# Reordering the first sixty microseconds of a fused streaming encoder step on one core

## The chip, the cores and the metric

The kernel runs on one core of a Trainium2 chip. The metric is the device time of one execution in microseconds. The median of three runs before the change is 427.3 us (427.24 to 427.64).

## The reference, cut to what matters

One layer of an encoder takes 1024 prompt rows and 8 x 16 sample rows of 1024 features, 1152 rows in all. What concerns the change is its front:

```python
mod = jax.nn.silu(c) @ w_ada + b_ada
shift, scale, gate = jnp.split(mod, 3, axis=-1)
h = (_layer_norm(x) * (1.0 + scale) + shift).astype(x.dtype)
proj = h @ w_in            # q, k, v, attention gate, pool input, pool gate
```

Behind it come rotary attention over a window with sinks, a pooling mixer, gates, an output projection, the residual and a second LayerNorm. All is fp32. Every large product is made of three fp32r products: with each operand split into a high and a low part, high by high, high by low and low by high.

## The kernel before, in words

The rows are cut into three chunks c = 0, 1, 2 of 384; the 1024 features are 8 slices k of 128. TensorE (PE) needs h with features on partitions. So VectorE (DVE) takes statistics of a tile of 128 rows (`x_stats`), GpSimd (POOL) makes the inverse deviation (`inv_std`), ScalarE (ACT) normalises the tile (`normalise`), PE transposes it slice by slice (`x_transpose`, `early_transpose`) into PSUM, and ACT makes the high part of h by scale and shift (`first_high`, `kept_high`, `h_high`). DVE writes the full h into a ring `hx` of five places (`h_full`, `kept_full`), and POOL subtracts to get the low part (`h_low`).

Scale and shift come from the adaptive part, in four pieces a = 0..3. Piece a serves slices 2a and 2a+1: `ada(a)` on PE multiplies by 2 MB of weights, which land in two halves; `evac_ada(a)` on ACT copies the result out; `select(a)` transposes it on PE; `modulation(a)` on DVE makes scale and shift and raises `mod_done`. Only then can h of slices 2a and 2a+1 be made.

The projection is a list of units: a unit is one block of 128 output columns for one chunk, 24 products of 384 columns. Units 0 to 3 are the first two blocks for chunks 0 and 1, and they are worked on together, two slices at a time: `first_products` for slices 0 and 1, then `high_pair(c, a)` and `low_pair(c, a)` for slices 2a and 2a+1. Units 4 and 5, chunk 2 of both blocks, follow, `high_products(4, ...)` with the last transposes between its slices. From unit 6 on each unit is a plain run of 24 products.

All order is written out by hand: each engine has its program and works strictly in its order, and semaphores hold it where an operand isn't ready. A numbered list `LATER` has the slices that are transposed late; `HI_ORDER` and `LOW_ORDER` fix the order in which ACT makes the high parts and POOL the low ones, and `DVE_ORDER` the order of DVE's reads out of PSUM. `xT` and `xT1` keep transposed slices in SBUF until their scale is known. `keep_busy` and `bridge` are products of zeros on PE. SyncE (SP) issues all loads in one order.

Of the kernel before, what the change touches and what calls it, by code (L numbers as in the profile page):

```python
# [160 lines left out]
HI_ORDER += [("p", 2, 0), ("p", 2, 1)] + [("p", c, k) for c in range(2) for k in (6, 7)]  # L161
# [9 lines left out]
DVE_COPIES = (4, 5)  # L171
# [58 lines left out]
def hybrid_step(nc, x_all, consts_d, w_ada, w_in, w_out, w_pool, kcT, vc, kc_tail, vc_tail,  # L230
# [72 lines left out]
    wo_raw = place("wo_raw", [P, RAW, D], at=r_raw)  # L303

# [87 lines left out]
    vte_done = sem("vte_done"); mlo_v = sem("mlo_v"); mlo_p = sem("mlo_p"); r_done = sem("r_done"); g_done = sem("g_done"); wlo_v = sem("wlo_v"); wlo_e = sem("wlo_e"); consts_v = sem("consts_v")  # L392
# [31 lines left out]
    def copied_second(eng, k):  # L424
        m = LATER.index(("e", 1, k))
        if m in DVE_COPIES:
            eng.wait_ge(hx_done, full_count(m))
        else:
            eng.wait_ge(xc1_a, m - DVE_COPIES[-1])
# [12 lines left out]
    with block as block:  # L442
# [3 lines left out]
        def _(sp):  # L446
# [63 lines left out]
            sp.dma_start(sinT[:], sin_d).then_inc(ld_cs, 16)  # L510
            load_w(3)
# [91 lines left out]
        def _(pe):  # L603
# [31 lines left out]
            def x_transpose(*ms):  # L635
                for m in ms:
# [4 lines left out]
                    if 4 <= m < 6:  # L641
                        pe.wait_ge(hx_done, full_count(m - 4))
                    elif m >= 6 and m - 2 in DVE_COPIES or m >= 12:
                        pe.wait_ge(hx_done, full_count(m - 2))
                    elif m >= 8:
                        pe.wait_ge(xc1_a, m - 2 - DVE_COPIES[-1])
# [268 lines left out]
            keep_busy(1)  # L915
# [6 lines left out]
            bridge(4)  # L922
            first_products(0, w_hi)
            first_products(2, w_hi)
            x_transpose(4, 5)
# [13 lines left out]
            ada(2)  # L939
            high_pair(1, 1)  # L940
            select(2)
            low_pair(0, 1)
# [53 lines left out]
        def _(act):  # L996
# [150 lines left out]
            second_copy(6, 7)  # L1147
# [55 lines left out]
        def _(dve):  # L1203
# [42 lines left out]
            def h_full(*ms):  # L1246

                for m in ms:
                    kind, c, k = LATER[m]
                    b = transposed_bank(m)  # L1250
                    dve.wait_ge(xt_done, m + 1)
# [17 lines left out]
                    if m < 2:  # L1269
                        dve.wait_ge(hhi_done, hi_count(LATER[m]))  # L1270
                    dve.tensor_scalar(hx[:, i % HX, 0:pw], b[:, 0:pw], s1T[:, k, 0:1], shT[:, k, 0:1], ALU.mult, ALU.add).then_inc(hx_done, 1)

            def kept_full(*xs_):
                for x in xs_:
# [9 lines left out]
                    dve.tensor_scalar(hx[:, i % HX, :], src, s1T[:, k, 0:1], shT[:, k, 0:1], ALU.mult, ALU.add).then_inc(hxe_v, 1)  # L1284

# [178 lines left out]
            early_copy(1, 3)  # L1464
# [6 lines left out]
            h_full(*DVE_COPIES)  # L1471
# [5 lines left out]
            modulation(2)  # L1477
            kept_full(*KEPT[4:8])
# [271 lines left out]
```

## Time and profile before

| | |
|---|---|
| median of three runs | 427.3 us |
| the profiled execution: its time | 427.56 us |
| the profiled execution: its span | 425.8 us |
| PE busy in the span | 415.2 us (98%) |
| DVE, ACT, POOL busy | 274.3, 132.4, 130.1 us |

The span runs from the first to the last instruction; the execution's own time is 1.76 us longer. A timeline row gives start and length in us, and merges neighbours of one line, so that the length of a merged row is from the first start to the last end; products overlap, so the step from one row's start to the next one's is what the row takes of PE's time. In brackets stands idle time of the engine and what ended it.

### The profile page before, as it was taken

How to read it: one execution, taken by the hardware profiler on the slowest of the kernel's cores; microseconds unless marked ns; L12 is line 12 of the kernel's file. 1: busy time of each engine (PE TensorE's matmuls, PEld its weight loads, DVE VectorE, ACT ScalarE, POOL GpSimd, SP SyncE). 2: the span in 40 equal slices, each digit the busy share in tenths (PEclk: the TensorE clock that was granted, in tenths of full speed). 3: DMA queues.
4: the chain of work that ended last, by engine and by line, in shares of the span. 5: the costliest groups of instructions: out<-in, count | busy, mean ns of one | idle time of the engine just before them, and what ended most of it. 6: DMA issues, size and time to landing. Idle time of an engine off the chain costs nothing.

```text
span 425.8 us, 6742 instructions
## 1 busy us (share of the span) xinstructions
PE 415.2 (98%) x2599; PEld 367.5 (86%) x2599; DVE 274.3 (64%) x548; ACT 132.4 (31%) x317; POOL 130.1 (31%) x103
## 2 busy tenths in 40 slices
PE   8999999999999999999999999999999999999993
PEld 3566898989999999889999999999998888888883
DVE  7679882111147676727756556674697988888875
ACT  3856631122110004424435354362581000000000
POOL 2377841221123221192243222421002333333300
PEclk9999999999999999999999999999999999999997
DMA  8999601526513301202100210101556232222231
GB/s 311 424 414 412 266 2 26 222 45 215 182 52 110 92 8 43 55 8 52 41 16 8 55 51 7 51 8 51 117 167 218 90 107 92 68 89 81 76 141 49
DMA packets 24071, 48.14 MB, mean 113 GB/s; under 512 B 11364, under 2 KB 14884, under 8 KB 22728
## 3 DMA queue, kind: packets, MB, share of 16 engines
q1 hardware_dynamic: 24040, 47.71, 32.9%
q8 instruction: 21, 0.34, 0.3%
q14 instruction: 10, 0.08, 0.1%
HBM read 41.71 MB, written 6.36 MB: 113 GB/s over the span
## 4 chain that ended last, share of the span: by engine, by line
PE 84%; DVE 2%; ACT 1%; POOL 1%; issue 0%; DVEq 0%; POOLq 0%; ACTq 0%
PE proj_ps L769 15%; PE proj_ps L771 15%; PE proj_ps L770 15%; PE proj_ps L899 8%; PE proj_ps L901 8%; PE proj_ps L900 8%; PE s_ps L805 3%; PE s_ps L828 2%; POOL h_lo L1593 1%; PE o_ps L852 1%; PE s_ps L623 1%; PE proj_ps L720 1%; PE proj_ps L707 1%; ACT Pb L1113 1%; PE o_ps L856 1%; PE o_ps L854 1%
## 5 line engine op out<-in xcount | busy, mean ns | idle before, releaser
L769 PE MATMUL proj_ps<-h_hi,w_hi 128*128 128x384 f32 x384 | 131.6, 343 | 0.0
L771 PE MATMUL proj_ps<-h_hi,w_lo 128*128 128x384 f32 x384 | 129.1, 336 | 0.0
L770 PE MATMUL proj_ps<-h_lo,w_hi 128*128 128x384 f32 x384 | 129.0, 336 | 0.0
L1581 POOL TENSOR_TENSOR w_lo<-w_raw,w_hi 128x1024 fp32r<-128x1024 f32 x16 | 40.9, 2559 | 144.7 <-ACT w_hi L1052 144.6
L769 PEld LDWEIGHTS proj_ps<-h_hi,w_hi 128*128 128x128 f32 x384 | 72.3, 188 | 2.1 <-issue 1.1
L770 PEld LDWEIGHTS proj_ps<-h_lo,w_hi 128*128 128x128 f32 x384 | 72.3, 188 | 0.0
L771 PEld LDWEIGHTS proj_ps<-h_hi,w_lo 128*128 128x128 f32 x384 | 72.2, 188 | 0.0
L899 PE MATMUL proj_ps<-wo_hi,m_hi 128*128 128x512 f32 (+1 forms) x152 | 58.7, 386 | 0.0
L900 PE MATMUL proj_ps<-wo_lo,m_hi 128*128 128x512 f32 (+1 forms) x152 | 58.4, 384 | 0.0
L901 PE MATMUL proj_ps<-wo_hi,m_lo 128*128 128x512 f32 (+1 forms) x152 | 58.4, 384 | 0.0
L1331 DVE SCALAR_TENSOR_TENSOR mixed<-th,proj_ps 128x384 f32<-128x384 f32 x24 | 13.3, 553 | 55.2 <-ACT th L1066 55.2
L1573 POOL TENSOR_TENSOR rstd<-veps,mhalf 128x1 f32<-128x1 f32 x18 | 9.9, 552 | 84.7 <-DVE veps L1222 84.7
L901 PEld LDWEIGHTS proj_ps<-wo_hi,m_lo 128*128 128x128 f32 x152 | 28.6, 188 | 6.2
L899 PEld LDWEIGHTS proj_ps<-wo_hi,m_hi 128*128 128x128 f32 x152 | 28.6, 188 | 6.2
L900 PEld LDWEIGHTS proj_ps<-wo_lo,m_hi 128*128 128x128 f32 x152 | 28.6, 188 | 6.1
L1651 POOL TENSOR_TENSOR m_lo<-mixed,m_hi 128x1024 fp32r<-128x1024 f32 x8 | 24.6, 3080 | 19.1 <-ACT m_hi L1126 19.1
L1126 ACT ACTIVATE m_hi<-mixed 128x1024 fp32r<-128x1024 f32 x9 | 9.5, 1059 | 67.0 <-PE proj_ps L901 64.9
L1052 ACT ACTIVATE w_hi<-w_raw 128x1024 fp32r<-128x1024 f32 x18 | 19.1, 1061 | 35.7 <-PE proj_ps L771 33.4
L1113 ACT ACTIVATE Pb<-s_ps,negm 128x192 f32<-128x192 f32 (+3 forms) x72 | 28.3, 410 | 0.0
L1066 ACT ACTIVATE th<-proj_ps 128x384 f32<-128x384 f32 x24 | 11.9, 494 | 49.7 <-PE proj_ps L771 49.5
L1593 POOL TENSOR_TENSOR h_lo<-hx,h_hi 128x384 fp32r<-128x384 f32 (+1 forms) x24 | 25.4, 1087 | 5.0 <-ACT h_hi L1046 2.7
L1558 DVE SCALAR_TENSOR_TENSOR yr<-yr,rstd,lnB 128x1024 f32<-128x1024 f32 (+1 forms) x10 | 25.8, 2591 | 0.3
(201 smaller groups left out, 613.9 us busy)
## 6 DMA issues: line engine op xcount, KB each, us to landing
w_raw<-w_in SPq DMA_DIRECT2D x18, 512.0 KB, 5.4
wada<-w_ada SPq DMA_DIRECT2D x8, 1024.0 KB, 18.6
xs<-x_all SPq DMA_DIRECT2D x9, 512.0 KB, 7.6
xf<-x_all SPq DMA_DIRECT2D x9, 512.0 KB, 4.1
wada_late<-w_ada SPq DMA_DIRECT2D x2, 2048.0 KB, 8.6
y_out<-yr SPq DMA_DIRECT2D x8, 512.0 KB, 2.9
wo_raw<-w_out SPq DMA_DIRECT2D x4, 512.0 KB, 3.4
wo_rest<-w_out SPq DMA_DIRECT2D x4, 512.0 KB, 9.5
```

The source lines that it names most:

```text
L769: pe.matmul(bank[:, 0:CW], w_hi[:, w, k, :], hi, start=(k == 0), stop=False)
L770: pe.matmul(bank[:, 0:CW], w_hi[:, w, k, :], lo, start=False, stop=False)
L771: mm = pe.matmul(bank[:, 0:CW], w_lo[:, w, k, :], hi, start=False, stop=(k == KT - 1))
L899: pe.matmul(o, m_hi[:, t % 2, k, :], wo_hi[:, k, w], start=(k == 0), stop=False)
L900: pe.matmul(o, m_hi[:, t % 2, k, :], wo_lo[:, k, w], start=False, stop=False)
L901: mm = pe.matmul(o, m_lo[:, t % 2, k, :], wo_hi[:, k, w], start=False, stop=(k == KT - 1))
L1052: act.activation(w_hi[:, b % 2], w_raw[:, b % RAW], ACT.Copy).then_inc(whi_done, 1)
L1113: e = act.activation(Pb[:, i % 2, j, 0:nk], src, ACT.Exp, bias=negm[:, i % 2, j:j + 1], scale=SCALE, accum_out=rs[:, i % 2, j:j + 1])
L1558: dve.scalar_tensor_tensor(r[:, w], r[:, w], rstd[:, TILES + t:TILES + t + 1], lnB[:, w], ALU.mult, ALU.add).then_inc(yb_done, 1)
L1581: pool.tensor_tensor(w_lo[:, b % 2], w_raw[:, b % RAW], w_hi[:, b % 2].bitcast(F32), ALU.subtract).then_inc(wlo_done, 1)
L1593: pool.tensor_tensor(h_lo[:, c, k, 0:pw], hx[:, i % HX, 0:pw], h_hi[:, c, k, 0:pw].bitcast(F32), ALU.subtract).then_inc(hlo_p, 1)
L1651: pool.tensor_tensor(m_lo[:, (t + 1) % 2], mixed[:, :, P * (t + 1):P * (t + 2)], m_hi[:, (t + 1) % 2].bitcast(F32), ALU.subtract).then_inc ...
```

## The change

- `LATER[0]` and `LATER[1]`, slices 0 and 1 of chunk 0, are copied by DVE from PSUM to a new SBUF buffer `xT0` (`first_copy`). ACT's `first_high` and DVE's `h_full` read them there. The buffer lies in the last of the four places of `w_raw`, so SP's load of weight block 3 waits for both readers.
- On PE `keep_busy(1)` goes, `x_transpose(4, 5)` moves ahead of the first product, and three of the four products of `bridge` go.
- `ada(2)` and `ada(3)` are cut in two halves each, with a `high_pair` between them; `select(2)` comes behind `low_pair(0, 1)`, `select(3)` behind `low_pair(0, 2)`.
- The first four slices of unit 4, with the last three transposes, come ahead of `low_pair(1, 3)`.
- DVE copies the transposed slices 8 and 9 of `LATER` that ACT copied; ACT's and POOL's orders take slices 6 and 7 of chunk 0 ahead of slices 0 and 1 of chunk 2, and those ahead of slices 6 and 7 of chunk 1; some of ACT's later steps change places.

The order of the two engines that wait or are waited for, at three places. First PE around the fourth adaptive piece, in the kernel before: L623 is `ada`, L656 and L651 `x_transpose`, L707 and L708 `high_pair`, L632 `select`, L720 `low_pair`.

```order
L708 MATMUL proj_ps<-h_hi,w_lo 128x384
L623 MATMUL s_ps<-wada_61,cpad 32x512 x8
L656 MATMUL s_ps<-consts,xs 128x128 x4
L707 MATMUL s_ps<-h_hi,w_hi 128x384
L708 MATMUL s_ps<-h_hi,w_lo 128x384
```

The whole piece comes ahead of `high_pair(1, 2)`, whose remaining products follow here. Behind that pair stood, in the kernel before:

```order
L707 MATMUL proj_ps<-h_hi,w_hi 128x384
L708 MATMUL proj_ps<-h_hi,w_lo 128x384
L632 MATMUL o_ps<-consts,part 128x128 x4
L720 MATMUL proj_ps<-h_lo,w_hi 128x384 x4
L651 MATMUL s_ps<-consts,xs 128x128 x4
L656 MATMUL s_ps<-consts,xs 128x128 x2
```

So `select(3)` had eight products between itself and its `ada`. The same place in the changed kernel, from the end of `high_pair(1, 2)` on; L627 is now `ada`, L636 `select`, L660 and L655 `x_transpose`, L724 `low_pair`, L711 and L712 the high products.

```order
L660 MATMUL s_ps<-consts,xs 128x128 x4
L627 MATMUL s_ps<-wada_61,cpad 32x512 x4
L724 MATMUL proj_ps<-h_lo,w_hi 128x384 x4
L636 MATMUL o_ps<-consts,part 128x128 x4
L724 MATMUL s_ps<-h_lo,w_hi 128x384 x2
L724 MATMUL proj_ps<-h_lo,w_hi 128x384 x2
L655 MATMUL s_ps<-consts,xs 128x128 x4
L660 MATMUL s_ps<-consts,xs 128x128 x2
```

The second half of the piece comes behind `high_pair(1, 2)`, and four products stand between it and `select(3)`. Second, ACT from `evac_ada(3)` on (L1007 `evac_ada`, L999 `normalise`, L1019 and L1014 `h_high`, L1046 `kept_high`), before:

```order
L1007 ACTIVATE part<-s_ps 128x512
L999 ACTIVATE xs<-xs,nmr,rstd 128x1024
L1019 ACTIVATE h_hi<-hx 128x256 x2
L1046 ACTIVATE h_hi<-xT,shT,s1T 128x384 x2
L1046 ACTIVATE h_hi<-xT_75,shT,s1T 128x384 x2
L1014 ACTIVATE h_hi<-hs 128x4x128
```

And in the changed kernel (L1013 `evac_ada`, L1005 `normalise`, L1052 `kept_high`, L1025 and L1020 `h_high`, L1067 `evac_unit`):

```order
L1013 ACTIVATE part<-s_ps 128x512
L1005 ACTIVATE xs<-xs,nmr,rstd 128x1024
L1052 ACTIVATE h_hi<-xT,shT,s1T 128x384 x2
L1025 ACTIVATE h_hi<-hx 128x256 x2
L1052 ACTIVATE h_hi<-xT_75,shT,s1T 128x384 x2
L1020 ACTIVATE h_hi<-hs 128x4x128
L1067 ACTIVATE vT<-proj_ps 128x384
```

The two high parts of chunk 2 (L1025) now stand between those of chunk 0 (out of `xT`) and of chunk 1 (out of `xT_75`, which is `xT1`). Third, PE where unit 4 begins, before (L651 and L656 `x_transpose`, L720 `low_pair(1, 3)`, L707 and L708 `high_products(4, ...)`):

```order
L651 MATMUL s_ps<-consts,xs 128x128 x4
L656 MATMUL s_ps<-consts,xs 128x128 x2
L720 MATMUL s_ps<-h_lo,w_hi 128x384 x2
L720 MATMUL proj_ps<-h_lo,w_hi 128x384 x2
L707 MATMUL proj_ps<-h_hi,w_hi 128x384
L708 MATMUL proj_ps<-h_hi,w_lo 128x384
```

And in the changed kernel, at the last of the first four slices of unit 4 (L660 `x_transpose`, L711 and L712 `high_products(4, ...)`, L724 `low_pair(1, 3)`):

```order
L660 MATMUL s_ps<-consts,xs 128x128 x2
L711 MATMUL proj_ps<-h_hi,w_hi 128x384
L712 MATMUL proj_ps<-h_hi,w_lo 128x384
L724 MATMUL s_ps<-h_lo,w_hi 128x384 x2
L724 MATMUL proj_ps<-h_lo,w_hi 128x384 x2
```

`low_pair(1, 3)` (L724) stands behind the last of the three interleaved transposes; before, it stood ahead of unit 4. The diff, cut to what is spoken of:

```diff
 HI_ORDER = [("p", c, k) for a in range(3) for c in range(2) for k in (2 * a, 2 * a + 1)]
-HI_ORDER += [("p", 2, 0), ("p", 2, 1)] + [("p", c, k) for c in range(2) for k in (6, 7)]
+HI_ORDER += [("p", c, k) for c in (0, 2, 1) for k in ((0, 1) if c == 2 else (6, 7))]
...
-DVE_COPIES = (4, 5)
+DVE_COPIES = (4, 5, 8, 9)
+ACT_COPIES = (6, 7)
...
+    xT0 = place("xT0", [P, 2, CW], at=r_raw + (RAW - 1) * D * 4)
...
             sp.dma_start(sinT[:], sin_d).then_inc(ld_cs, 16)
+            sp.wait_ge(hhi_done, hi_count(("p", 0, 1)))
+            sp.wait_ge(hx_done, full_count(1))
             load_w(3)
...
             early_transpose(0, 1)
-            keep_busy(1)
             ada(0, range(0, 4))
...
             early_transpose(4, 5)
-            bridge(4)
+            x_transpose(4, 5)
+            bridge(1)
             first_products(0, w_hi)
             first_products(2, w_hi)
-            x_transpose(4, 5)
             ada(1, range(0, 4))
...
             high_pair(0, 1)
-            ada(2)
+            ada(2, range(0, 4))
             high_pair(1, 1)
+            ada(2, range(4, KT))
+            low_pair(0, 1)
             select(2)
-            low_pair(0, 1)
             x_transpose(8, 9)
             low_pair(1, 1)
             high_pair(0, 2)
-            ada(3)
+            ada(3, range(0, 4))
+            high_pair(1, 2)
             x_transpose(10, 11)
-            high_pair(1, 2)
+            ada(3, range(4, KT))
+            low_pair(0, 2)
             select(3)
-            low_pair(0, 2)
+            low_pair(1, 2)
             x_transpose(12, 13)
-            low_pair(1, 2)
             high_pair(0, 3)
             high_pair(1, 3)
             x_transpose(14)
             low_pair(0, 3)
             x_transpose(15, 16)
+            high_products(4, range(0, 4), range(17, len(LATER)))
             low_pair(1, 3)
-            high_products(4, range(KT), range(17, len(LATER)))
+            high_products(4, range(4, KT))
...
             kept_high(1, 4, 5)
-            second_copy(8, 9)
             normalise(7)
             evac_ada(3)
             normalise(8)
+            kept_high(0, 6, 7)
             h_high(("p", 2, 0), ("p", 2, 1))
-            kept_high(0, 6, 7)
             kept_high(1, 6, 7)
-            h_high(("s", 2, 0), ("p", 2, 2), ("p", 2, 3))
+            h_high(("s", 2, 0))
             evac_unit(1)
+            h_high(("p", 2, 2), ("p", 2, 3))
             h_high(("s", 2, 1))
+            h_high(("p", 2, 4), ("p", 2, 5))
             evac_unit(3)
-            h_high(*[("p", 2, k) for k in range(4, KT)])
+            h_high(("p", 2, 6), ("p", 2, 7))
...
+            def first_copy(*ms):
+                for m in ms:
+                    dve.wait_ge(xt_done, m + 1)
+                    dve.tensor_copy(xT0[:, m, :], transposed_bank(m)[:, 0:CW]).then_inc(xc0_v, 1)
...
-            early_copy(1, 3)
+            early_copy(1)
+            first_copy(0, 1)
+            early_copy(3)
...
             modulation(2)
+            h_full(*DVE_COPIES[2:4])
             kept_full(*KEPT[4:8])
```

## Rows read from the trace of the kernel before

**Rows 1.** The page, busy time by engine.

```profile
PE 415.2 (98%) x2599; PEld 367.5 (86%) x2599; DVE 274.3 (64%) x548; ACT 132.4 (31%) x317; POOL 130.1 (31%) x103
```

**Rows 2.** Timeline of PE, 31 to 62 us.

```profile
31.84 1.92 PE L623 MATMUL s_ps<-wada,cpad 128*32 128x512 f32 x16
...
35.18 0.60 PE L632 MATMUL o_ps<-consts,part 128*128 128x128 f32 x4
...
37.67 0.34 PE L707 MATMUL proj_ps<-h_hi,w_hi 128*128 128x384 f32 x1
...
42.89 0.60 PE L632 MATMUL o_ps<-consts,part 128*128 128x128 f32 x4
...
45.38 0.34 PE L707 MATMUL proj_ps<-h_hi,w_hi 128*128 128x384 f32 x1
...
48.16 0.38 PE L656 MATMUL s_ps<-consts,xs 128*128 128x128 f32 x2
...
51.06 0.44 PE L720 MATMUL s_ps<-h_lo,w_hi 128*128 128x384 f32 x1 [0.83 <-POOL h_lo L1593]
...
61.14 0.34 PE L769 MATMUL proj_ps<-h_hi,w_hi 128*128 128x384 f32 x1
```

**Rows 3.** Timeline of PE, 14 to 25 us.

```profile
14.18 1.02 PE L736 MATMUL proj_ps<-vnew 128*128 128x512 f32 x2
...
17.12 1.06 PE L623 MATMUL s_ps<-wada,cpad 128*32 128x512 f32 x8
...
20.05 1.06 PE L742 MATMUL s_ps<-vnew 128*128 128x128 f32 x8
...
22.69 0.82 PE L656 MATMUL s_ps<-consts,xs 128*128 128x128 f32 x6
23.44 1.06 PE L623 MATMUL s_ps<-wada,cpad 128*32 128x512 f32 x8
24.44 0.61 PE L681 MATMUL proj_ps<-h_hi,w_lo 128*128 128x384 f32 x2
```

**Rows 4.** The load of piece 0's second half, issued at 4.6 us.

```profile
DMA to landing us min/median/max: 12.4/12.4/12.4
```

**Rows 5.** Timeline of ACT.

```profile
20.30 1.23 ACT L1026 ACTIVATE h_hi<-s_ps,shT,s1T 128x384 fp32r<-128x384 f32 x2
...
33.83 0.60 ACT L1007 ACTIVATE part<-s_ps 128x512 f32<-128x512 f32 x1 [2.11 <-PE s_ps L623]
...
36.47 2.51 ACT L1046 ACTIVATE h_hi<-xT,shT,s1T 128x384 fp32r<-128x384 f32 x4 [0.20 <-DVE s1T L1243]
...
43.43 0.71 ACT L1019 ACTIVATE h_hi<-hx 128x256 fp32r<-128x256 f32 x2
44.17 2.51 ACT L1046 ACTIVATE h_hi<-xT,shT,s1T 128x384 fp32r<-128x384 f32 x4
```

**Rows 6.** Timeline of DVE.

```profile
17.05 0.56 DVE L1289 COPY xT<-proj_ps 128x384 f32<-128x384 f32 x1 [1.70 <-PE proj_ps L665]
...
27.81 0.32 DVE L1240 TENSOR_REDUCE o_ps<-o_ps 128x36 f32<-128x144 f32 x1 [2.43 <-PE o_ps L632]
...
50.07 0.68 DVE L1257 TENSOR_TENSOR hs<-s_ps,s1T 128x512 f32<-128x512 f32 x1
50.79 0.77 DVE L1259 TENSOR_TENSOR hs<-hs,shT 128x512 f32<-128x512 f32 x1
51.48 0.53 DVE L1271 TENSOR_SCALAR hx<-s_ps,s1T,shT 128x256 f32<-128x256 f32 x1
```

**Rows 7.** Line L1284 (`kept_full` on DVE): duration ns min/median/max, first and last start.

```profile
L1284 DVE TENSOR_SCALAR hx<-xT,s1T,shT x12: 470/792/1236, 28.5 to 48.2; 128x384 f32<-128x384 f32 x12
```

**Rows 8.** Timeline of SP's issues.

```profile
24.24 2.75 SPq L459 DMA_DIRECT2D w_raw<-w_in  x1
```

**Rows 9.** PE from 2 to 8 us, the products of zeros at the start.

```profile
2.02 6.30 PE L736 MATMUL proj_ps<-vnew 128*128 128x512 f32 x7 [2.02 <-DVE vnew L1454]
```

**Rows 10.** Busy time by engine in one stretch (PE, PEld, DVE, ACT, POOL), PE's clock, DMA.

```profile
13.00:21.00 8.00, 7.88 (x61) 5.01 (x59) 4.21 (x29) 6.40 (x10) 2.62 (x5) 1.00 1.02 422
```

More of the change, by code:

```diff
@@ L391, in hybrid_step @@
     d_done = sem("d_done"); max_done = sem("max_done"); p_done = sem("p_done"); pt2_done = sem("pt2_done"); mix_done = sem("mix_done")
-    vte_done = sem("vte_done"); mlo_v = sem("mlo_v"); mlo_p = sem("mlo_p"); r_done = sem("r_done"); g_done = sem("g_done"); wlo_v = sem("wlo_v"); wlo_e = sem("wlo_e"); consts_v = sem("consts_v")
+    vte_done = sem("vte_done"); mlo_v = sem("mlo_v"); mlo_p = sem("mlo_p"); r_done = sem("r_done"); g_done = sem("g_done"); wlo_v = sem("wlo_v"); wlo_e = sem("wlo_e"); xc0_v = sem("xc0_v"); consts_v = sem("consts_v")
     wph_done = sem("wph_done"); wpl_done = sem("wpl_done"); dhi_done = sem("dhi_done"); dlo_done = sem("dlo_done")
@@ L428, in copied_second @@
         else:
-            eng.wait_ge(xc1_a, m - DVE_COPIES[-1])
+            eng.wait_ge(xc1_a, ACT_COPIES.index(m) + 1)
     def w_low_done(eng, b):
@@ L641, in x_transpose @@
                     if 4 <= m < 6:
-                        pe.wait_ge(hx_done, full_count(m - 4))
+                        pe.wait_ge(xc0_v, m - 3)
                     elif m >= 6 and m - 2 in DVE_COPIES or m >= 12:
@@ L645, in x_transpose @@
                     elif m >= 8:
-                        pe.wait_ge(xc1_a, m - 2 - DVE_COPIES[-1])
+                        pe.wait_ge(xc1_a, ACT_COPIES.index(m - 2) + 1)
                     if kind == "s":
@@ L1024, in first_high @@
                     act.wait_ge(mod_done, 1)
-                    act.wait_ge(xt_done, m + 1)
-                    act.activation(h_hi[:, c, k, :], transposed_bank(m)[:, 0:CW], ACT.Identity, bias=shT[:, k, 0:1],
+                    act.wait_ge(xc0_v, m + 1)
+                    act.activation(h_hi[:, c, k, :], xT0[:, m, :], ACT.Identity, bias=shT[:, k, 0:1],
                                    scale=s1T[:, k, 0:1]).then_inc(hhi_done, 1)
@@ L1146, in _ @@
             kept_high(1, 2, 3)
-            second_copy(6, 7)
+            second_copy(*ACT_COPIES)
             evac_ada(2)
@@ L1249, in h_full @@
                     kind, c, k = LATER[m]
-                    b = transposed_bank(m)
-                    dve.wait_ge(xt_done, m + 1)
+                    b = xT0[:, m, :] if m < 2 else transposed_bank(m)
+                    if m < 2:
+                        dve.wait_ge(xc0_v, m + 1)
+                    else:
+                        dve.wait_ge(xt_done, m + 1)
                     if kind == "s":
@@ L1268, in h_full @@
                     dve.wait_ge(mod_done, k // 2 + 1)
-                    if m < 2:
-                        dve.wait_ge(hhi_done, hi_count(LATER[m]))
                     dve.tensor_scalar(hx[:, i % HX, 0:pw], b[:, 0:pw], s1T[:, k, 0:1], shT[:, k, 0:1], ALU.mult, ALU.add).then_inc(hx_done, 1)
@@ L1284, in kept_full @@
                     dve.tensor_scalar(hx[:, i % HX, :], src, s1T[:, k, 0:1], shT[:, k, 0:1], ALU.mult, ALU.add).then_inc(hxe_v, 1)
+            def first_copy(*ms):
+                for m in ms:
+                    dve.wait_ge(xt_done, m + 1)
+                    dve.tensor_copy(xT0[:, m, :], transposed_bank(m)[:, 0:CW]).then_inc(xc0_v, 1)
             def early_copy(*es):
@@ L1470, in _ @@
             early_copy(5)
-            h_full(*DVE_COPIES)
+            h_full(*DVE_COPIES[0:2])
             w_low(1)
```

## The prediction

> **What bounds the kernel now.** The page comes first: PE is busy for 415.2 of 425.8 us, and no other engine for more than two thirds of the span [rows 1]. Then PE's timeline: the reader is to see that from its first product to the units it stands still once, for 0.83 us at 51.06, where `low_pair(1, 3)` waits for POOL's last low part of chunk 1, and that unit 6 begins at 61.14 [rows 2]. From there on each unit follows the one before, so the change is worth what it does to that 61.14, one to one. Before it, three chains feed PE: the load, ada, select and modulation of each quarter of the slices; ACT's high parts; POOL's low parts. I walked PE's order through the changed program step by step, with steps taken from the rows: a product 0.174 (sixteen from 45.38 to 48.16 [rows 2]); six transposes with the step into what follows 0.75 (22.69 to 23.44), so 0.11 each; half of an adaptive piece 1.00 (23.44 to 24.44) [rows 3], with about 0.1 more on entry and 0.1 on leaving (an estimate: 0.61 for two products behind it [rows 3], where 0.17 + 0.34 would do).
>
> **1. The product of zeros ahead of ada(0): nothing.** It takes from 14.18 to 15.13 [rows 3]. But the second half of piece 0 lands at 17.0 (issued at 4.6, 12.4 us [rows 4]) and its products start at 17.12 [rows 3]. Without the filler PE waits there instead. The load is the cover.
>
> **2. Transposes ahead of the first product: 0.6 us gained.** The four bridge products take 20.05 to 21.11 [rows 3]. In their place come six transposes, 0.66, and one bridge product, about 0.25: the first product still finds PE free at about 21, where ACT's first high part sets it. The 0.75 us of transposes between the products and ada(1) goes. ACT now reads SBUF: two high parts out of PSUM take 1.23, so 0.6 apart, four out of SBUF 2.51, again 0.6 apart and each some 0.03 longer [rows 5]; I take 0.1 off for that and 0.1 for the step from products into ada. ada(1) starts at 22.87 in place of 23.44.
>
> **3. Copies and waits: nothing.** DVE's two copies lie in its wait of 1.70 before 17.05 [rows 6]; without that cover they would cost about two times 0.5. DVE's two h parts then come from SBUF. Such reads took 470 to 1236 ns, the long ones beside POOL's subtractions [rows 7], so the two may be 0.3 us quicker or 1.2 us later together; behind them DVE has 2.43 us idle before 27.81 [rows 6], which takes either. The Trainium skill has a rule for these lengths (SBUF — State Buffer, section SBUF: two separate sides): DVE in a two-port mode and GpSimd hold a shared pair of ports in turn, and the loser waits for the whole instruction. The trace's spread agrees; by that rule the price would again be POOL's one instruction, inside the idle time. SP's new wait stands ahead of a load that SP only reached at 24.24 [rows 8], behind its earlier issues; the readers are done by about 23. If they weren't, weight block 3 and the small load behind it would land later by as much, and neither is wanted before unit 6 runs.
>
> **4. ada(2) in halves: the 0.6 is lost.** ada(2) begins at 31.27 in place of 31.84 [rows 2]. Its first half ends at 32.27, `high_pair(1, 1)` at 33.76 (8 x 0.174 + 0.1), the second half runs 33.86 to 34.86, `low_pair(0, 1)` ends at 35.66 (4 x 0.174 + 0.1). Only then comes select(2): 35.66 against 35.18 [rows 2]. A piece in halves costs PE about 0.4 more than a whole one: 0.2 in itself (two of 1.06 [rows 3] for one of 1.92 [rows 2]) and 0.2 in steps; and a low pair now stands ahead of the select. From select to the first high part ACT starts took 1.29 (35.18 to 36.47 [rows 2, 5]); so it starts at 36.95, is ready at 37.66, the second at 38.27. PE reaches `high_pair(0, 2)` at 37.46, stands for 0.25 and again for 0.25, and leaves it at 39.4. Before, it ran from 37.67 and ended at 39.05 [rows 2]. PE is now 0.3 late.
>
> **5. ada(3) in halves: modulation 1.4 us late.** First half 39.5 to 40.5, `high_pair(1, 2)` to 42.0, four transposes to 42.4, second half 42.5 to 43.5. ACT's copy takes 0.60 [rows 5], so select(3) starts at 44.3; before, 42.89 [rows 2]. There the eight products of the pair hid the copy and more; now only four do. SP's load of the fifth piece, which waits for ada(3), goes out 2.5 us later, but is wanted only behind unit 7. Nothing hides the late select, since the high parts of slices 6 and 7 hang on it: ACT's first starts at 45.6 in place of 44.17 [rows 5].
>
> **6. ACT's new order: 0.6 us more for chunk 1.** Two high parts of chunk 2, 0.71 (43.43 to 44.14, with overlap 0.62 [rows 5]), now come behind the modulation, between chunk 0's and chunk 1's, where ACT had done them while it waited. Chunk 1's come at 48.1 and 48.7, 2.0 late. PE's slack ahead of them was 0.5 (44.17 + 0.71 against 45.38 [rows 2, 5]) and it has less to do between select(3) and `high_pair(0, 3)`. That pair starts at 46.35 in place of 45.38; `high_pair(1, 3)` ends at 49.8 in place of 48.16 [rows 2]: **1.65 us late.**
>
> **7. Unit 4 ahead of low_pair(1, 3): nothing, net.** The wait of 0.83 [rows 2] goes, since 1.5 us of products and three transposes now cover POOL. Late next is DVE's chain for the samples: product 0.68, sum 0.77, next slice 0.53 [rows 6]. The second transposes between unit 4's slices wait for the first of these, 0.3, the third for the other two, 0.65. Then ACT's copy of unit 3 stands ahead of the last two high parts of chunk 2, and PE has two slices (0.7) in which ACT does a copy (below the 0.60 of the wider one [rows 5]) and a part of 0.3 to 0.4: 0.35 more. With 0.1 for the bank of unit 4 that is 1.4 us of waits. From 48.16 to 61.14 went 12.98 us [rows 2] for 56 products and 14 transposes, 11.3, with some 0.3 of steps: before, too, 1.4 of waits, 0.83 of them at one place. So unit 6 starts at 62.8. Both ends: none of the new waits, 1.4 less; each half as long again, 0.7 more.
>
> **The sum**: 0 - 0.6 + 0.9 (steps 4: from 0.6 early to 0.3 late) + 1.35 (5 and 6) + 0 = +1.65 us of 425.8, a span of 427.45. The profiled execution's own time is 1.76 above its span and 0.26 above the median; carried to the median, 427.3 + 1.65 = **428.9 us**. About 0.2% (0.85 us) is what a measurement can tell from no change. With the ends of steps 3 and 7 this case's own range is 428.0 to 429.9.
>
> **The rivals.** *The late waits vanish.* If DVE and ACT run ahead behind `high_pair(1, 3)`, the 1.4 of step 7 doesn't come, and the time is 427.3 + 0.25 = 427.6: no change. For it: DVE waits less on POOL's ring, as the last low parts are no longer rushed. Against it: the sample chain starts only when PE's transposes of that place are done, and they are late by the same 1.65.
>
> *Faster: the selects are not late.* Should modulation of slices 4 to 7 be ready before PE wants it, in spite of select's place, PE keeps the 0.6, saves the 0.83 and pays only the 0.2 of each cut: 0.6 + 0.83 - 0.4 = 1.0 gained, 426.3. It decides at one point: select(3) must start by about 43.4, half a us past its 42.89, which is the slack of step 6. For it: other parts of the trace show slack that I may have booked twice. Against it: of the 13.0 us between 31.27 and 44.3 all but 0.5 is PE's own work in its written order, for which no wait need be assumed.
>
> *The clock falls.* With the filler gone, PE stands for about 0.3 and 0.8 us before 17.1, and has transposes to 21. At the start seven products of zeros ran at 0.88 each (6.30 for seven [rows 9]), against 0.47 at 14.18 [rows 3]: half speed at the start, so the filler had a purpose. That start lost 7 x 0.41 = 2.9 us. If PE fell back to 1.2 GHz and lost as much again, up to 2.9 us would come on top, 431.8. Against it: from 13 to 21 us PE's clock was 1.00 of full, 2.4 GHz [rows 10], and the wait of 0.83 at 51.06 was followed by products at full pace. The Trainium skill (TensorE: Matmul & The Clock Gate, Part 1: The HAM clock gate) has the clock fall to half after an idle stretch and come back after sustained work; no run here shows such a fall in mid-kernel.
>
> **How the numbers follow.** The forecast 0.68; the vanished waits (or anything else that ends within 0.85 us of the old time) 0.19; faster 0.09; the clock 0.04. Faster by over 0.2%: the third case, 0.09. Within: the second, 0.19 (and a little of the forecast's lower edge, 0.02). Slower: 0.70. The range reaches from 426.8, which leaves most of the faster case out, to 430.2, which leaves out the clock: 0.13 and some of the tails, 0.06.
>
> **What would show it.** In PE's timeline after: ada(1) at 22.9; select(2) at about 35.7 and select(3) at about 44.3, each the row to look at first; `high_pair(0, 3)` held by ACT; no wait on POOL in `low_pair(1, 3)`, but waits on DVE between the slices of unit 4 and one on ACT before its slice 6; unit 6 at 62.8. The forecast is wrong if select(3) starts before 43.4, if PE's products between 17 and 23 us run at half pace, or if the time up to unit 6 is as said but the rest of the span, 364.7 us before, is not.

## The result, and the profile after

The changed kernel takes 429.3 us in the median of five runs (429.12 to 429.87), the kernel before 427.43 in its five: ratio 1.0047, with an interval of 1.0032 to 1.0062. It is slower, by 1.9 us; forecast were 428.9 and +1.65. The profiled execution took 429.87 us with a span of 427.9.

Where the 2.1 us of span lie is told by the stretches up to unit 6 and from it on. Busy time by engine (PE, PEld, DVE, ACT, POOL), PE's clock and DMA, first before:

```profile
0.00:61.14 61.14, 58.04 (x324) 41.14 (x325) 48.64 (x128) 35.10 (x53) 34.61 (x47) 1.00 0.79 318
61.14:425.80 364.66, 357.19 (x2276) 326.38 (x2275) 225.64 (x421) 97.30 (x264) 95.52 (x56) 0.99 0.25 79
```

And after:

```profile
0.00:63.27 63.27, 58.60 (x317) 39.65 (x318) 51.95 (x132) 33.84 (x51) 34.63 (x47) 1.00 0.77 307
63.27:427.90 364.63, 357.25 (x2276) 326.45 (x2275) 225.52 (x421) 97.30 (x264) 95.50 (x56) 0.99 0.25 79
```

The last 364.6 us are the same. Unit 6 begins 2.13 us later, and PE's clock is full in both first stretches. PE's timeline after, the rows that answer to [rows 2, 3]:

```profile
14.41 1.06 PE L627 MATMUL s_ps<-wada,cpad 128*32 128x512 f32 x8 [0.53 <-DMA wada<-w_ada]
...
16.91 1.07 PE L627 MATMUL s_ps<-wada,cpad 128*32 128x512 f32 x8 [0.62 <-DMA wada<-w_ada]
...
22.65 1.06 PE L627 MATMUL s_ps<-wada,cpad 128*32 128x512 f32 x8
...
31.04 1.06 PE L627 MATMUL s_ps<-wada,cpad 128*32 128x512 f32 x8
...
33.64 1.06 PE L627 MATMUL s_ps<-wada,cpad 128*32 128x512 f32 x8
...
35.46 0.63 PE L636 MATMUL o_ps<-consts,part 128*128 128x128 f32 x4
...
42.41 1.07 PE L627 MATMUL s_ps<-wada,cpad 128*32 128x512 f32 x8
...
44.21 0.65 PE L636 MATMUL o_ps<-consts,part 128*128 128x128 f32 x4
...
46.30 0.44 PE L711 MATMUL proj_ps<-h_hi,w_hi 128*128 128x384 f32 x1
...
48.12 0.44 PE L711 MATMUL s_ps<-h_hi,w_hi 128*128 128x384 f32 x1
...
49.87 0.38 PE L660 MATMUL s_ps<-consts,xs 128*128 128x128 f32 x2
...
51.81 0.34 PE L712 MATMUL proj_ps<-h_hi,w_lo 128*128 128x384 f32 x1
52.62 0.44 PE L660 MATMUL s_ps<-consts,xs 128*128 128x128 f32 x2 [0.47 <-DVE hs L1267]
...
53.88 0.44 PE L660 MATMUL s_ps<-consts,xs 128*128 128x128 f32 x2 [0.48 <-DVE hx L1279]
...
56.82 0.44 PE L711 MATMUL proj_ps<-h_hi,w_hi 128*128 128x384 f32 x1 [0.19 <-ACT h_hi L1025]
...
63.27 0.34 PE L773 MATMUL proj_ps<-h_hi,w_hi 128*128 128x384 f32 x1
```

PE stands for the loads at 14.41 and 16.91, where the filler had been. `ada(1)` (22.65) is earlier than before, `select(2)` (35.46) 0.28 later, `select(3)` (44.21) 1.32 later, `high_pair(0, 3)` (46.30) 0.92 later and the end of `high_pair(1, 3)` (49.87) 1.71 later. The wait on POOL is gone; three smaller ones stand in its place, two on DVE and one on ACT. ACT's timeline, answering to [rows 5]:

```profile
34.78 0.60 ACT L1013 ACTIVATE part<-s_ps 128x512 f32<-128x512 f32 x1 [3.85 <-PE s_ps L627]
...
43.55 0.60 ACT L1013 ACTIVATE part<-s_ps 128x512 f32<-128x512 f32 x1 [3.13 <-PE s_ps L627]
44.04 1.23 ACT L1005 ACTIVATE xs<-xs,nmr,rstd 128x1024 f32<-128x1024 f32 x1
45.54 1.31 ACT L1052 ACTIVATE h_hi<-xT,shT,s1T 128x384 fp32r<-128x384 f32 x2 [0.27 <-DVE s1T L1250]
46.75 0.71 ACT L1025 ACTIVATE h_hi<-hx 128x256 fp32r<-128x256 f32 x2
47.37 1.30 ACT L1052 ACTIVATE h_hi<-xT,shT,s1T 128x384 fp32r<-128x384 f32 x2
```

ACT idles 3.13 us until `ada(3)` is whole, then has the copy, a normalisation and all high parts in one run: chunk 1's high parts (47.37) are PE's next wait, seen in the 0.60 from one slice's first product to the next behind 48.12.

The two L1013 rows also tell what holds the selects. The copy of the third piece ends at 35.38 and `select(2)` starts at 35.46; the copy of the fourth ends at 44.15 and `select(3)` starts at 44.21. Before, the copies ended 0.75 and 1.15 us ahead of their selects (34.43 against 35.18 [rows 2, 5], 41.74 against 42.89). So a select placed directly behind its piece's second half could start at most 0.08 earlier: what makes it late is the late end of the piece itself.

**A measure for small parts.** The second half of piece 0 starts where its load lands, at 17.12 us before and 16.91 after; in the 14 profiles of this study it starts anywhere from 16.03 to 17.50. That moves all that follows by as much, and with it the time of a run. So beside the medians I give the distance from that start to unit 6's. Before it is 61.14 - 17.12 = 44.02 [rows 2, 3], after 63.27 - 16.91 = 46.36: **+2.34 us**. What comes behind unit 6's start is the same in all 14: the execution's time less that start is 366.4 to 366.6 us. The measure rests on one profile for each kernel, and another load can still be the late one behind piece 0 (it is in k_samples_late).

### The profile page after: what moved, and what is told of

It reads as the page before. It is cut to its first block, busy times and chain, and to the rows that moved or that the text cites. A ratio compares the mean times of both kernels' runs of the same rounds, so it can differ in the third digit from the quotient of the medians.

```text
span 427.9 us, 6731 instructions
## 1 busy us (share of the span) xinstructions
PE 415.8 (97%) x2591; PEld 366.1 (86%) x2591; DVE 277.5 (65%) x552; ACT 131.1 (31%) x315; POOL 130.1 (30%) x103
## 4 chain that ended last, share of the span: by engine, by line
PE 83%; DVE 3%; ACT 2%; issue 1%; POOL 0%; DVEq 0%; ACTq 0%; POOLq 0%
PE proj_ps L773 15%; PE proj_ps L774 15%; PE proj_ps L775 15%; PE proj_ps L903 8%; PE proj_ps L905 8%; PE proj_ps L904 8%; PE s_ps L809 3%; PE s_ps L832 2%; PE o_ps L856 1%; PE s_ps L627 1%; PE proj_ps L724 1%; ACT Pb L1119 1%; PE o_ps L863 1%; PE o_ps L860 1%; PE o_ps L858 1%
```

## The experiments

My theory: the late selects make the loss, through the chain select, modulation, high parts; the cut itself, the filler and unit 4's place are small. "Late selects" stands for the late pieces with their selects: no run moves a select without its piece. The rivals: the cut itself; ACT's order; unit 4's place; the missing filler, by PE's clock; a front that does not gain. Diffs of the first group are against the changed kernel, those of the second against the kernel before, or e_front_only where that is said; "distance" is the measure above, and +0.00 in it stands for the 44.02 of before.

| run | median us (runs) | ratio to before, interval | piece 0's half, unit 6 | distance |
|---|---|---|---|---|
| changed kernel | 429.3 (5) | 1.0047, 1.0032 to 1.0062 | 16.91, 63.27 | +2.34 |
| a_ada3_whole | 428.9 (5) | 1.0041, 1.0028 to 1.0053 | 17.14, 62.28 | +1.12 |
| b_ada23_whole | 428.23 (11) | 1.0017, 1.0008 to 1.0026 | 16.70, 61.25 | +0.53 |
| c_act_order | 430.21 (5) | 1.0072, 1.0057 to 1.0086 | 16.56, 62.85 | +2.27 |
| d_unit4_behind | 429.58 (5) | 1.0052, 1.0039 to 1.0064 | 16.03, 62.45 | +2.40 |
| g_filler_back | 429.97 (5) | 1.0055, 1.0043 to 1.0068 | 17.28, 63.61 | +2.31 |
| e_front_only | 427.08 (11) | 0.9992, 0.9982 to 1.0001 | 17.02, 60.48 | -0.56 |
| f_halves_only | 430.17 (5) | 1.0061, 1.0048 to 1.0073 | 16.51, 63.13 | +2.60 |
| i_late_whole | 429.98 (5) | 1.0055, 1.0042 to 1.0067 | 17.12, 63.55 | +2.41 |
| j_cut_on_time | 427.91 (11) | 1.0008, 0.9999 to 1.0017 | 17.45, 61.97 | +0.50 |
| m_front_copies | 427.83 (11) | 1.0003, 0.9994 to 1.0011 | 16.32, 60.43 | +0.09 |
| h_front_unit4 | 427.14 (11) | 0.9989, 0.9980 to 0.9998 | 17.50, 60.97 | -0.55 |
| k_samples_late | 426.80 (11) | 0.9982, 0.9973 to 0.9991 | 16.26, 59.87 | -0.41 |

### One part of the change undone

**The fourth piece whole again, its select in the old place.**

```diff
             high_pair(0, 2)
-            ada(3, range(0, 4))
-            high_pair(1, 2)
+            ada(3)
             x_transpose(10, 11)
-            ada(3, range(4, KT))
+            high_pair(1, 2)
+            select(3)
             low_pair(0, 2)
-            select(3)
-            low_pair(1, 2)
             x_transpose(12, 13)
+            low_pair(1, 2)
```

> The changed kernel with the fourth adaptive piece whole again and its place as before (ahead of high_pair(1, 2), select(3) behind that pair); all else as changed. Late selects (the theory): select(3) moves from 44.2 to about 43.2 us, the high parts of slices 6 and 7 about 1.0 earlier, high_pair(1, 3) ends at about 48.8 in place of 49.9, time 428.3 us. Rival, the cut itself: only PE's 0.4 us for two halves instead of one piece comes back, 428.9. Rival, unit 4: the time is lost behind high_pair(1, 3), so unit 6 hardly moves, 429.2.

1.22 us of the distance come back (2.34 to 1.12). `select(3)` starts at 43.34 in place of 44.21, counted from piece 0's half at 26.20 in place of 27.30. The median falls by 0.4 only, and the two intervals overlap; the piece's part is told by the profiles.

**Both pieces whole, both selects in the old places** (the third piece put back in the same way).

> The changed kernel with the third and the fourth adaptive piece whole and in their places of before. Late selects (the theory): select(2) at about 34.4 and select(3) at about 42.4 us, high_pair(1, 3) ends at about 48.1, so 1.7 us come back, 427.6, about the time before the change. Rival, the cuts themselves: 0.8 us, 428.5. Rival, unit 4: 0.2 or less, 429.1.

1.81 us come back, and here the median falls clearly, by 1.07. But 0.53 stay, although the gain of step 2 is still in the program. One PE row that the forecast had nowhere:

```profile
43.84 0.63 PE L655 MATMUL s_ps<-consts,xs 128*128 128x128 f32 x4 [0.67 <-ACT xs L1003]
```

Transposes of the last tile wait for its normalisation. With the selects late, PE came too late to notice. What delays it is shown by m_front_copies below.

**ACT's and POOL's old order of the high and low parts.**

```diff
-HI_ORDER += [("p", c, k) for c in (0, 2, 1) for k in ((0, 1) if c == 2 else (6, 7))]
+HI_ORDER += [("p", 2, 0), ("p", 2, 1)] + [("p", c, k) for c in range(2) for k in (6, 7)]
...
-            kept_high(0, 6, 7)
             h_high(("p", 2, 0), ("p", 2, 1))
+            kept_high(0, 6, 7)
             kept_high(1, 6, 7)
```

> The changed kernel with the order of before in ScalarE's high parts and GpSimd's low parts (slices 0 and 1 of chunk 2 ahead of slices 6 and 7 of both chunks); all else as changed. The prediction put 0.6 us on this order. Theory, after a look at the changed trace: ScalarE's normalise of the last tile now ends only 0.27 us before the late modulation, so the two parts of chunk 2 find little idle time ahead of it and only 0.2 us come back, 429.1. As the prediction had it: 0.6 us, 428.7.

The distance is the same within 0.07, and the median is no better than after's (the intervals overlap). ACT's timeline with the old order:

```profile
43.68 1.23 ACT L1005 ACTIVATE xs<-xs,nmr,rstd 128x1024 f32<-128x1024 f32 x1
44.81 0.71 ACT L1025 ACTIVATE h_hi<-hx 128x256 fp32r<-128x256 f32 x2
45.42 2.50 ACT L1052 ACTIVATE h_hi<-xT,shT,s1T 128x384 fp32r<-128x384 f32 x4
```

There is no idle time any more for the two parts of chunk 2: the normalisation stands behind the late copy of `ada(3)`. In the old order they hold chunk 0's parts back (PE idles 0.27 for the first of them at 46.17), in the new one chunk 1's. Counted from piece 0's half, `high_pair(1, 3)` ends at 32.75 in place of 32.96, so the theory's 0.2 is there at that point; by unit 6 0.07 of it is left.

**Unit 4 whole behind low_pair(1, 3), as before.**

```diff
-            high_products(4, range(0, 4), range(17, len(LATER)))
             low_pair(1, 3)
-            high_products(4, range(4, KT))
+            high_products(4, range(KT), range(17, len(LATER)))
```

> The changed kernel with unit 4 whole behind low_pair(1, 3) again. The prediction: the waits behind high_pair(1, 3) are of one size either way, 429.3 within 0.3. Rival, unit 4's split is what costs: PE waits for GpSimd once (up to 0.9 us) but no longer for VectorE's sample chain (0.47 and 0.48 in the trace) nor for ScalarE (0.2), so that 0.6 us come back, 428.7.

0.06 apart: with the selects late, unit 4's place is worth nothing either way. The wait on POOL is back, and one on ACT longer than after's; both waits on DVE are gone. PE's timeline:

```profile
51.99 0.44 PE L724 MATMUL s_ps<-h_lo,w_hi 128*128 128x384 f32 x1 [0.96 <-POOL h_lo L1608]
...
55.98 0.44 PE L711 MATMUL proj_ps<-h_hi,w_hi 128*128 128x384 f32 x1 [0.45 <-ACT h_hi L1024]
```

0.96 + 0.45 there against 0.47 + 0.48 + 0.19 here, with the steps into them.

**The filler back.**

```diff
             early_transpose(0, 1)
+            keep_busy(1)
             ada(0, range(0, 4))
```

> The changed kernel with the one product of zeros ahead of ada(0) put back. Theory: it stands in PE's wait for the load, so nothing changes, 429.3. Rival, its loss costs clock: PE gets faster somewhere behind 14 us, 426.5 to 429.

No effect: 0.03. The wait for piece 0's second half is 0.38 with the filler and 0.62 without.

### One part of the change alone

**The front alone**: `xT0`, the transposes ahead of the first product, `bridge(1)`, no filler.

```diff
             early_transpose(0, 1)
-            keep_busy(1)
...
-            bridge(4)
+            x_transpose(4, 5)
+            bridge(1)
             first_products(0, w_hi)
             first_products(2, w_hi)
-            x_transpose(4, 5)
```

> The kernel before with the change's front alone: xT0, the two transposes ahead of the first product, no filler product, one bridge product. All pieces, orders and unit 4 as before. Theory: ada(2) begins 0.6 us earlier, but the high parts of slices 4 and 5 hang on VectorE's statistics of the eighth tile, which its load sets, and the fourth piece's second half on its load; 0.1 to 0.4 us remain, 427.1. Rival, it all arrives: 426.8. Rival, PE's clock falls without the filler: up to 2.9 us slower, 430.

The distance shrinks by 0.56, what step 2 had (0.6). The median is 0.39 lower, and its interval just reaches no change. The distance fits the rival that all of it arrives, the median the theory; the late loads that the theory named hold nothing in this profile (one like them does in that of k_samples_late). PE's timeline at the loads:

```profile
14.52 1.07 PE L627 MATMUL s_ps<-wada,cpad 128*32 128x512 f32 x8 [1.44 <-DMA wada<-w_ada]
...
17.02 1.06 PE L627 MATMUL s_ps<-wada,cpad 128*32 128x512 f32 x8 [0.62 <-DMA wada<-w_ada]
```

PE stood idle for 1.44 and 0.62 us here, and eight products still take 1.06 to 1.07, as with the filler [rows 3].

**The halves and late selects alone** (the lines of the diff from `ada(2)` to `x_transpose(12, 13)`, put into the kernel before).

> The kernel before with the change's cut pieces alone: ada(2) and ada(3) in halves, the selects and transposes in the changed places; all else as before. Late selects (the theory): select(2) at about 36.1 and select(3) at about 44.8 us, 1.4 to 2.0 us slower, 429.1. Rival, the cuts themselves: 0.8 us slower, 428.2. Rival, the loss comes from unit 4 or from the orders: 427.6.

+2.60: the whole loss, and more, without any other part of the change; 1.4 to 2.0 was expected. Counted from piece 0's half, `select(2)` starts at 35.64 - 16.51 = 19.13 and `select(3)` at 44.37 - 16.51 = 27.86, where before it was 18.06 and 25.77 [rows 2, 3]: 1.07 and 2.09 later.

**Late but not cut**: the kernel before with whole pieces in the places of the second halves, and the selects late.

```diff
-            ada(2)
             high_pair(1, 1)
-            select(2)
+            ada(2)
             low_pair(0, 1)
+            select(2)
...
-            ada(3)
+            high_pair(1, 2)
             x_transpose(10, 11)
-            high_pair(1, 2)
-            select(3)
+            ada(3)
             low_pair(0, 2)
-            x_transpose(12, 13)
+            select(3)
             low_pair(1, 2)
+            x_transpose(12, 13)
```

> The kernel before with whole adaptive pieces at the late places: ada(2) whole behind high_pair(1, 1) and select(2) behind low_pair(0, 1); ada(3) whole behind high_pair(1, 2) and its transposes, select(3) behind low_pair(0, 2). No piece is cut. Late selects (the theory): as the halves alone, less the steps of the cuts, 1.7 to 2.3 us slower than before, unit 6 starting that much later after piece 0's second half. Rival, the cuts cost: no slower than before by more than 0.3 us.

+2.41, a little past the range. PE's timeline, each piece in one row of 16 and its select 2.65 and 2.66 us behind its start:

```profile
33.22 1.92 PE L623 MATMUL s_ps<-wada,cpad 128*32 128x512 f32 x16
...
35.87 0.65 PE L632 MATMUL o_ps<-consts,part 128*128 128x128 f32 x4
...
42.11 1.92 PE L623 MATMUL s_ps<-wada,cpad 128*32 128x512 f32 x16
...
44.77 0.65 PE L632 MATMUL o_ps<-consts,part 128*128 128x128 f32 x4
```

**Cut but not late**: the kernel before with each first half moved forward, ahead of the pair before it; second halves and selects in place.

```diff
-            high_pair(0, 1)
-            ada(2)
+            ada(2, range(0, 4))
+            high_pair(0, 1)
+            ada(2, range(4, KT))
...
-            high_pair(0, 2)
-            ada(3)
+            ada(3, range(0, 4))
+            high_pair(0, 2)
+            ada(3, range(4, KT))
```

> The kernel before with both pieces cut, but the first halves moved forward, ahead of high_pair(0, 1) and high_pair(0, 2), and the second halves and the selects in the places of before. Late selects (the theory): select(3) comes only by PE's own extra time late, 0.4 us a piece, so 0.6 to 0.9 us slower than before, of the 2.6 that the halves alone cost. Rival, the cuts cost: as the halves alone, 2 us or more slower.

+0.50 at unit 6. Counted from piece 0's half, `select(2)` starts at 18.43 against 18.06 and `select(3)` at 26.47 against 25.77, so the first cut costs PE 0.37 and the second 0.33; step 4 had 0.4 each. The stretch from the end of `high_pair(1, 3)` to unit 6 gives 0.20 of that back (12.78 in place of 12.98). PE's timeline of the fourth piece:

```profile
38.46 1.07 PE L623 MATMUL s_ps<-wada,cpad 128*32 128x512 f32 x8
...
41.05 1.07 PE L623 MATMUL s_ps<-wada,cpad 128*32 128x512 f32 x8
...
43.92 0.60 PE L632 MATMUL o_ps<-consts,part 128*128 128x128 f32 x4
```

With eight products between piece and select again, the select follows the second half's start by 2.87. Lateness, not the cut, is what the loss hangs on.

**The front with DVE's copies of slices 8 and 9**, which ACT makes in e_front_only; the diff is against that.

```diff
-DVE_COPIES = (4, 5)
-ACT_COPIES = (6, 7, 8, 9)
+DVE_COPIES = (4, 5, 8, 9)
+ACT_COPIES = (6, 7)
...
-            second_copy(8, 9)
...
             modulation(2)
+            h_full(*DVE_COPIES[2:4])
             kept_full(*KEPT[4:8])
```

> The front alone plus VectorE in ScalarE's place for the copies of the transposed slices 6 and 7 of chunk 1. In the trace of the changed kernel with both pieces whole PE stood 0.67 us for the normalise of the last tile. Theory: the two copies push VectorE's work on slices 4 and 5, the last statistics and so that normalise back by about 1 us; unit 6 starts 0.5 to 0.7 us later than with the front alone. Rival: the copies are free on either engine: as the front alone, 427.1.

0.65 more than e_front_only in the distance, 0.75 in the median. That is the larger part of the 1.09 by which the distance of b_ada23_whole lies above that of e_front_only, and the wait of 0.67 for the last normalisation is the same. DVE's timeline shows the two copies ahead of the last tile's statistics:

```profile
35.45 1.02 DVE L1267 COPY xT<-s_ps 128x384 f32<-128x384 f32 x2 [0.41 <-PE s_ps L660]
...
39.35 0.68 DVE L1216 BATCH_NORM_STATS2 bnst<-xs 128x6 f32<-128x512 f32 x1
```

And e_front_only, without them:

```profile
38.87 0.68 DVE L1217 BATCH_NORM_STATS2 bnst<-xs 128x6 f32<-128x512 f32 x1
```

Counted from piece 0's half, the statistics start at 39.35 - 16.32 = 23.03 against 38.87 - 17.02 = 21.85, so 1.18 later. ACT and PE get it next:

```profile
42.08 1.24 ACT L1002 ACTIVATE xs<-xs,nmr,rstd 128x1024 f32<-128x1024 f32 x1 [1.73 <-POOL nmr L1587]
```

```profile
43.46 0.63 PE L655 MATMUL s_ps<-consts,xs 128*128 128x128 f32 x4 [0.67 <-ACT xs L1002]
```

### Towards a version that beats both

**The front with two slices of unit 4 ahead of low_pair(1, 3)**, without transposes among them, and `evac_unit(1)` earlier on ACT; the diff is against e_front_only.

```diff
+            high_products(4, range(0, 2))
             low_pair(1, 3)
-            high_products(4, range(KT), range(17, len(LATER)))
+            high_products(4, range(2, KT), range(17, len(LATER)))
...
-            h_high(("s", 2, 0), ("p", 2, 2), ("p", 2, 3))
+            h_high(("s", 2, 0))
             evac_unit(1)
+            h_high(("p", 2, 2), ("p", 2, 3))
```

> A try for a faster kernel: the front of the change alone, with only the first two slices of unit 4 (no transposes between them) ahead of low_pair(1, 3), and ScalarE's copy of unit 1 ahead of the high parts of chunk 2's slices 2 and 3. Theory: the wait of 0.83 us on GpSimd shrinks to below 0.4 and no new one comes, since these two slices' high parts are long there: 0.4 to 0.8 us below the front alone, 426.6. Rival, that wait only moves to the next slices of unit 4: as the front alone, 427.1.

Nothing over the front alone (-0.55 against -0.56). The wait on POOL shrinks: the first two products of `low_pair(1, 3)` take 0.76, to 51.16, in place of 1.53 before (49.81 to 51.34). PE stands at another place:

```profile
50.40 0.92 PE L724 MATMUL s_ps<-h_lo,w_hi 128*128 128x384 f32 x2
...
54.37 0.44 PE L711 MATMUL proj_ps<-h_hi,w_hi 128*128 128x384 f32 x1 [0.35 <-ACT h_hi L1023]
```

**The same, with DVE's second sample low part behind the last full parts**, against h_front_unit4.

```diff
-            samples_low(1)
             h_full(18, 19)
+            samples_low(1)
```

> The front with two early slices of unit 4, as in the run before, and VectorE's low part of the samples' second half behind the last two full slices of chunk 2 instead of ahead of them. In that run's trace PE's step at unit 4's fifth slice took 0.68 us, held by ScalarE's high part, which waits for VectorE behind that low part. Theory: about 0.5 us of it goes and nothing new is late, 0.4 us below that run: 426.7, clear of the kernel before. Rival: the wait moves to the products that need that low part, no change, 427.1.

426.80 us, ratio 0.9982 with an interval of 0.9973 to 0.9991: the lowest median here, 0.34 below h_front_unit4. The profile shows less of a gain: the wait on ACT has moved on by one slice. The step of 0.68 in h_front_unit4 stands ahead of unit 4's seventh slice, not its fifth; that slice comes without a wait now, and the eighth is held by 0.25:

```profile
53.88 0.44 PE L711 MATMUL proj_ps<-h_hi,w_hi 128*128 128x384 f32 x1 [0.25 <-ACT h_hi L1023]
```

From the end of `high_pair(1, 3)` to unit 6 go 12.89 us, in h_front_unit4 13.02. The distance is no better (-0.41 against -0.55) for another reason. In this profile DVE's statistics of the seventh tile wait for its load, ACT's normalisation and its high parts of slices 4 and 5 come later by it, and PE is 0.26 later at `ada(3)` than in h_front_unit4, counted from piece 0's half. DVE's timeline:

```profile
31.33 0.70 DVE L1219 BATCH_NORM_STATS2 bnst<-xs 128x6 f32<-128x512 f32 x1 [1.16 <-DMA xs<-x_all]
```

Without that the distance would be about -0.67 (an estimate: -0.41 - 0.26). How much of the gain is this edit's and how much the front's stays open: the interval overlaps that of h_front_unit4 (0.9980 to 0.9998).

## Why the prediction held, and where it did not

Slower, and by about the amount, was right, for the reason given. The forecast took piece 0's half at 17.12, the profile after had it at 16.91. Counted from there, the path that was walked and the path measured:

| place | forecast | measured | apart |
|---|---|---|---|
| ada(1) | 5.75 | 5.74 | -0.01 |
| select(2) | 18.54 | 18.55 | +0.01 |
| select(3) | 27.18 | 27.30 | +0.12 |
| high_pair(0, 3) | 29.23 | 29.39 | +0.16 |
| end of high_pair(1, 3) | 32.68 | 32.96 | +0.28 |
| unit 6 | 45.68 | 46.36 | +0.68 |

**Step 1, the filler.** Right: nothing, by g_filler_back. The rival of the falling clock is out: PE idles twice and the products keep their pace (e_front_only), and its granted clock is 1.00 up to unit 6.

**Step 2, the transposes ahead.** Right: 0.6 forecast, 0.56 measured alone, and `ada(1)` where it was said.

**Step 3, copies and waits.** Right for the two copies that it priced. It did not price the other two that the change gives to DVE, slices 8 and 9 of `LATER`. They cost 0.65 in a kernel whose selects are in time (m_front_copies), by way of the statistics of the last tile. In the changed kernel the late select covers them, since PE comes to those transposes at 45.42 without a wait. So the omission cost the forecast little; it would have cost a forecast of b_ada23_whole its sign.

**Steps 4 and 5, the halves.** Right in places and in mechanism: the copy behind the late second half is what `select(3)` waits for, as step 5 has it. Late pieces without a cut lose 2.41 (i_late_whole), cuts without lateness 0.50 (j_cut_on_time). The price of a cut, set at 0.4, was near: 0.37 and 0.33 of PE's time there. The rival that the selects are not late falls: `select(3)` starts at 44.21, past the 43.4 from which it was to decide.

**Step 6, ACT's new order.** The place was right (chunk 1's high parts hold PE), the cause was not: it put 0.6 us on the order, and of that the old order gives 0.21 back at the end of `high_pair(1, 3)` and 0.07 at unit 6 (c_act_order). What makes the parts late is mainly the late end of `ada(3)`, which takes away the idle time in which ACT had made chunk 2's parts. This is a part of step 5's term that was booked as one of its own. The sum does not show it.

**Step 7, unit 4.** With the selects late its place is worth nothing, as said (0.06 by d_unit4_behind), and the waits forecast on DVE and ACT stand where POOL's had been. But "nothing" was also the sum's term for the whole stretch from the end of `high_pair(1, 3)` to unit 6, and that took 63.27 - 49.87 = 13.40 in place of 12.98 [rows 2]. **This is the mis-sized term: 0 forecast, +0.42 measured**, most of the 0.69 that the sum missed. The rival of the vanishing waits falls with it: they grew. Of the waits that the step listed, the first on DVE was set too low: 0.3 forecast, 0.64 measured (0.81 from 51.81 to 52.62, less 0.17 for the product). The second was 0.63 for 0.65, ACT's 0.35 as forecast.

The sample chain is what those two wait for. Counted from piece 0's half, its second product starts 2.03 later than before (51.89 against 50.07), where PE at the end of `high_pair(1, 3)` is 1.92 later; yet the chain's sum ahead of it (47.10 against 46.37) is only 0.94 later. DVE's timeline after:

```profile
47.10 0.85 DVE L1269 TENSOR_TENSOR hs<-hs,shT 128x512 f32<-128x512 f32 x1
47.88 1.98 DVE L1292 TENSOR_SCALAR hx<-xT,s1T,shT 128x384 f32<-128x384 f32 x2
49.77 1.05 DVE L1279 TENSOR_SCALAR hx<-s_ps,s1T,shT 128x256 f32<-128x256 f32 x2
50.74 1.22 DVE L1307 TENSOR_TENSOR h_lo<-hs,h_hi 128x512 fp32r<-128x512 f32 x1
51.89 0.68 DVE L1267 TENSOR_TENSOR hs<-s_ps,s1T 128x512 f32<-128x512 f32 x1
```

The same six instructions before, up to the 50.07 of [rows 6]:

```profile
46.37 0.80 DVE L1259 TENSOR_TENSOR hs<-hs,shT 128x512 f32<-128x512 f32 x1
47.09 1.56 DVE L1284 TENSOR_SCALAR hx<-xT,s1T,shT 128x384 f32<-128x384 f32 x2
48.57 0.99 DVE L1271 TENSOR_SCALAR hx<-s_ps,s1T,shT 128x256 f32<-128x256 f32 x2
49.47 0.68 DVE L1294 TENSOR_TENSOR h_lo<-hs,h_hi 128x512 fp32r<-128x512 f32 x1
```

From 47.10 to 51.89 are 4.79 us, from 46.37 to 50.07 3.70, with no idle time in either: 1.09 us more of DVE's time for the same work, 0.41 of it in the two full parts out of `xT` and 0.55 in the low part. POOL subtracts beside them without a pause after:

```profile
46.39 10.12 POOL L1609 TENSOR_TENSOR h_lo<-hx,h_hi 128x384 fp32r<-128x384 f32 x10 [3.15 <-ACT h_hi L1052]
```

The Trainium skill (SBUF — State Buffer, section SBUF: two separate sides) has a DVE instruction with two SBUF inputs and a GpSimd instruction that reads SBUF take a shared pair of ports in turn, for a whole instruction each. The low part's 0.68 and 1.22 agree with that; that this is the cause here was argued from the rows and not tried by itself.

Nor is DVE's chain the only way to lose that time. With unit 4 as before the same stretch takes 13.29 us in f_halves_only and 13.31 in i_late_whole, and 13.47 in d_unit4_behind, where PE has no wait on DVE. So late pieces alone lengthen it by 0.31 to 0.33, with unit 4 in its old place; b_ada23_whole, without late pieces but with unit 4 moved, has 13.25. Which wait carries the loss differs from kernel to kernel, and no run shows one cause for it.

**The sum.** By the distances: the front -0.56, DVE's copies +0.65, unit 4 and the orders +0.44 (b_ada23_whole less m_front_copies), the halves and their selects +1.81 on top: +2.34. The halves alone cost 2.60, so a part of them lies over the other losses. The +0.44 in the middle is the least settled. It is a difference of two profiles; the medians differ by 0.40 the same way, but their intervals overlap. It lies behind `high_pair(1, 3)`, 13.25 us to unit 6 against 12.70, where b_ada23_whole has waits of 0.40 and 0.47 on DVE and 0.19 on ACT among unit 4's slices and m_front_copies one of 0.70 on POOL. With the selects late, unit 4's place and the order made 0.06 and 0.07, so these prices hold only for the kernel in which they were taken; unit 4 and the orders were not tried apart with the selects in time.

## What to carry to other kernels

Work that starts a chain through other engines (here a piece's last product, with the copy, the select, the modulation and the high parts behind it) is to be placed by when the chain's end is wanted, not by where it fits among its own engine's work. With two pieces ending so late in f_halves_only that their selects came 1.07 and 2.09 us later, 2.60 were lost at unit 6. The step that looks late need not be the one to move: here the selects started within 0.08 of the copy's end, and only the piece could bring them forward. Walking the bounding engine's written order with durations from the trace, and asking at each wait who is late next, gave each place up to the end of `high_pair(1, 3)` within 0.3 us. When a step moves from one engine to another, every instruction behind it on the new engine needs a look: what two copies delayed was seen three engines further on.

## What the runs showed of the hardware

- The load of piece 0's second half let its products start between 16.03 and 17.50 us in 14 profiles, with the same loads issued ahead of it. Single times of one kernel differ by up to 1.9 us (e_front_only, 426.02 to 427.93), about what the whole change is worth.
- In e_front_only PE, idle for 1.44 us and, 2.5 us later, for 0.62, kept its pace behind both: eight products in 1.07 and 1.06 us, at a granted clock of 1.00.
- DVE's low part of 128 x 512 took 0.68 us before and 1.22 after, with POOL subtracting beside it in both; a full part out of SBUF cost 0.74 on average before and 0.95 after at the same place (1.48 and 1.89 for two).
